# Raw values, squared norm factor on the keys, one accumulator for squares, staged input loads

### Which function is being tuned?

```python
def rmsnorm(x, g):
    y = xf * lax.rsqrt(jnp.mean(xf * xf, axis=-1, keepdims=True) + EPS)
    return (y * g.astype(jnp.float32)).astype(x.dtype)
...
    proj = xn @ w_in                       # xn = rmsnorm(x, norm_mix)
    bg, cg, vc, q, k, v, r, g1 = [proj[..., offs[i]:offs[i + 1]] for i in range(len(SIZES_IN))]
...
    z = (g1 @ w_gate2 + b_gate).astype(jnp.float32)
    logf = (jax.nn.log_sigmoid(z) / GLA_TAU).reshape(b, t, GLA_HEADS, GLA_DK)
    o, s_new = gla_chunked(q, k, v, logf, s0)   # S_t = diag(f_t) S_(t-1) + k_t^T v_t, o_t = q_t S_t
```

### Which lines change?

The values are copied from PSUM as they are, without the factor, two tiles in one instruction; `pe_rcm` goes. The logarithm of the mean square is kept (`lnr`), and the keys are multiplied by the exponential of the gate sum minus it, which is the square of the factor. Squares of both inputs go to one accumulator each, all added on VectorE; GpSimd adds none. ScalarE takes half of the gain multiplications. An input load waits for the one two places before it, the third weight slab waits for block 3, the prefix loads wait for block 14. Tiles of head 1's values fill TensorE between the gates of the first heads; their slabs come earlier, to two units of their own, and are loaded a second time later on.

```diff
     slab(('k', 0), w_k[0], KC, 128)
     slab_v(('v', 0), w_v[0])
-    for key in (('q', 0), ('k', 1), ('q', 1), ('k', 2), ('q', 2), ('k', 3), ('q', 3)):
+    slab(('q', 0), w_q[0], KC, 128)
+    slab_v(('v', 1), w_v[1])
+    for key in (('k', 1), ('q', 1), ('k', 2), ('q', 2), ('k', 3), ('q', 3)):
         slab(key, (w_k if key[0] == 'k' else w_q)[key[1]], KC, 128)
-    slab_v(('v', 1), w_v[1])
     slab_v(('v', 2), w_v[2])
-    slab_v(('v', 'again'), w_v[0])
+    slab_v(('v', 'one'), w_v[1])
     slab_v(('v', 3), w_v[3])
+    slab_v(('v', 'zero'), w_v[0])
...
     def pe_rs():
-        pe.wait_ge(*at('acc1', 13))
-        pe.wait_ge(*at('acc0', 14))
-        pe.wait_ge(*at('sq', 15))
+        pe.wait_ge(*at('acc0', 15))
         for (a, b, own, c0), g in zip(RSP, RS_OF):
-            if own == 7:
-                claim([7], 'rs', 1)
-            for x in (acc1, acc0, sqs[1][:, 1, :]):
-                i_ = mm(BK[own][:, c0:c0 + b - a], onesf[:, :], x[:, a:b], x is acc1, x is not acc1 and x is not acc0)
+            if own == 4:
+                claim([4], 'rs', 1)
+            i_ = mm(BK[own][:, c0:c0 + b - a], onesf[:, :], acc0[:, a:b], True, True)
             if own != 0 and own != 1:
                 i_.then_inc(*up('pe_head', ('rs', g)))
 
-    def pe_rcm():
...
+    def pe_v(wv, h, p, own=None, last=False):
+        tiles = TILES[p:p + 2] if p else TILES[0:1]
+        bk = turn('v', h, p) if own is None else claim([own], 'v', h, p)
+        for i, (c, n) in enumerate(tiles):
+            for k in range(KC):
+                if h > 0 and p == 1 and i == 0 and k % 8 == 0:
+                    pe.wait_ge(*at('slab', index['v', h, k // 8]))
+                i_ = mm(bk[0:n, i * 256:(i + 1) * 256], RA[:, k, c:c + n], wv(k), k == 0, k == KC - 1)
+        i_.then_inc(*up('pe_head', ('v', h, p), *([done_with(('v', h, 0)), done_with(('v', h, 1))] if last else [])))
...
     def pe_heads():
         pe_start()
         wv, wk = halves('v', 0), [slab_tile(('k', 0))]
+        pe_v(wv, 0, 7, 7)
         pe_rs()
-        pe_rcm()
-        rot[0] = 0
-        pe_gate(0, 'm', g1T, NT)
-        pe_v(wv, 0, 7, 9)
-        pe_v(wv, 0, 0, 1, True)
-        rot[0] = 0
+        pe_v(wv, 0, 0, 5, True)
+        pe.wait_ge(*at('slab', index['q', 0]))
+        wq = slab_tile(('q', 0))
+        pe_fm(wq, RA, C3, ('qt', 0), which=(0,), own=(6, 5, 4))
+        pe_gate(0, 'm', g1T, NT, (4, 7, 0))
+        pe_fm(wq, RA, C3, ('qt', 0), ('q', 0), (1, 2), (6, 5, 4))
+        wv = halves('v', 1)
+        pe_v(wv, 1, 1)
         pe_gate(1, 'm', g1T, NT)
-        pe_qmain(0)
-        for h in (1, 2):
-            pe_gate(h + 1, 'm', g1T, NT)
+        pe_v(wv, 1, 3)
+        for h in (1, 2, 3):
             pe.wait_ge(*at('slab', index['k', h]))
             wk.append(slab_tile(('k', h)))
             pe_fm(wk[h], RA, C3, ('kt', h))
+            if h < 3:
+                pe_gate(h + 1, 'm', g1T, NT)
             pe_qmain(h)
-        pe.wait_ge(*at('slab', index['k', 3]))
-        wk.append(slab_tile(('k', 3)))
-        pe_fm(wk[3], RA, C3, ('kt', 3))
-        pe_qmain(3)
...
-        bs = [ROT[rot[0] % 8], ROT[(rot[0] + 1) % 8]]
-        rot[0] += 2
-        pe_sums('rsp', accp, C3P, bs, 'pe_head', [('accp', 14), ('accp', 15)])
-        wv = halves('v', 1)
-        pe_v(wv, 1, 0, 2)
+        bs = [ROT[(rot[0] + i) % 8] for i in range(3)]
+        rot[0] += 3
+        pe_sums('rsp', [accp], C3P, bs, 'pe_head', [('accp', 15)])
+        pe_v(wv, 1, 5)
+        pe_v(wv, 1, 7)
         pe_gate(0, 'p', g1Tp, NP)
...
+    def act_v(h, *ps):
+        for p in ps:
+            act.wait_ge(*at('v', h, p))
+            act.copy(out=v_out(h, p), in_=v_bank(h, p)).then_inc(*up('act_head', ('free', 'v', h, p)))
+    def v_out(h, p):
+        return vt[:, p:p + 2, h * 256:(h + 1) * 256] if p else vt[0:68, 0, h * 256:(h + 1) * 256]
+    def v_bank(h, p):
+        bk = BK[bank['v', h, p]]
+        return bk[:, :].rearrange("p (t v) -> p t v", t=2) if p else bk[0:68, 0:256]
...
     def act_rs():
         for g in range(3):
             act.wait_ge(*at('rs', g))
             if g == 0:
-                out, src = rstd[:, 0:444].rearrange("p (c t) -> p c t", c=3), pa[:, :, 364:512]
+                ln, out = (t[:, 0:444].rearrange("p (c t) -> p c t", c=3) for t in (lnr, rstd))
+                src = pa[:, :, 364:512]
             else:
                 a, b, own, c0 = RSP[g + 2]
-                out, src = rstd[:, a:b], BK[own][:, c0:c0 + b - a]
-            act.activation(out=out, in_=src, func=AF.Ln, scale=1.0 / D, bias=EPS).then_inc(*up('act_head', ('free', 'rs', g)))
+                ln, out, src = lnr[:, a:b], rstd[:, a:b], BK[own][:, c0:c0 + b - a]
+            act.activation(out=ln, in_=src, func=AF.Ln, scale=1.0 / D, bias=EPS).then_inc(*up('act_head', ('free', 'rs', g)))
             act.wait_ge(*at('free', 'rs', g))
-            act.activation(out=out, in_=out, func=AF.Exp, scale=-0.5).then_inc(*up('act_head', ('rstd', g)))
-    def vmain(h):
-        return lambda t: vt[:, t, h * 256:(h + 1) * 256]
+            act.activation(out=out, in_=ln, func=AF.Exp, scale=-0.5).then_inc(*up('act_head', ('rstd', g)))
...
     def act_e1(h):
-        act.wait_ge(*at('scan', h, 'm'))
-        if h > 0:
-            act.wait_ge(*at('free', 'kt', h - 1, 2))
-        act.activation(out=scr[1][:, :], in_=gbuf[h % 2][:, :], func=AF.Exp, scale=1.0 / 16).then_inc(*up('act_head', ('e1', h)))
+        act.wait_ge(*at('m1', h))
+        act.activation(out=scr[1][:, :], in_=scr[1][:, :], func=AF.Exp, scale=1.0).then_inc(*up('act_head', ('e1', h)))
 
     def act_e2(h):
-        if h > 0:
-            act.wait_ge(*at('free', 'qt', h - 1, 2))
-        act.activation(out=scr[2][:, :], in_=gbuf[h % 2][:, :], func=AF.Exp, scale=-1.0 / 16).then_inc(*up('act_head', ('e2', h)))
+        act.wait_ge(*at('m2', h))
+        act.activation(out=scr[2][:, :], in_=scr[2][:, :], func=AF.Exp, scale=-0.5).then_inc(*up('act_head', ('e2', h)))
...
             st, sq = stg[p % 4], sqs[p % 2]
             act.wait_ge(*at('x', 2 * p))
-            if p >= 3:
-                act.wait_ge(*at('acc0', 2 * p - 4))
-                act.wait_ge(*at('acc1', 2 * p - 3))
-            if p == 0:
-                act.activation(out=acc0[:, :], in_=st[:, 0, :], func=AF.Square).then_inc(*up('act_head', ('sq', 0)))
-                act.activation(out=acc1[:, :], in_=st[:, 1, :], func=AF.Square).then_inc(*up('act_head', ('sq', 1)))
-            elif p < 7:
-                act.activation(out=sq[:, :, :], in_=st[:, :, :], func=AF.Square).then_inc(*up('act_head', ('sq', 2 * p), ('sq', 2 * p + 1)))
-            else:
-                act.activation(out=sq[:, 0, :], in_=st[:, 0, :], func=AF.Square).then_inc(*up('act_head', ('sq', 14)))
-                act.wait_ge(*at('x', 15))
-                act.activation(out=sq[:, 1, :], in_=st[:, 1, :], func=AF.Square).then_inc(*up('act_head', ('sq', 15)))
+            act.activation(out=RA[:, 2 * p, :], in_=st[:, 0, :], func=AF.Copy, scale=gains[:, 0, 2 * p:2 * p + 1]).then_inc(*up('act_head', ('xg', 2 * p)))
+            if p >= 2:
+                act.wait_ge(*at('acc0', 2 * p - 4) if p > 2 else at('acc0', 1))
+            act.activation(out=(sq[:, 0, :] if p else acc0[:, :]), in_=st[:, 0, :], func=AF.Square).then_inc(*up('act_head', ('sq', 2 * p)))
+            if p >= 2:
+                act.wait_ge(*at('acc0', 2 * p - 3))
+            act.wait_ge(*at('x', 2 * p + 1))
+            act.activation(out=sq[:, 1, :], in_=st[:, 1, :], func=AF.Square).then_inc(*up('act_head', ('sq', 2 * p + 1)))
+        act.wait_ge(*at('sq', 15))
+        act_v(0, 1, 5)
         act_rs()
-        bk = BK[bank['rcm',]]
-        act.wait_ge(*at('rcm'))
-        act.copy(out=rcol[0:68, 0:1], in_=bk[0:68, 0:1])
-        act.copy(out=rcol[:, 1:9], in_=bk[:, 1:9]).then_inc(*up('act_head', ('free', 'rcm'), ('rcol', 'm')))
-        act_v(0, 'm', TILES, 0, vmain(0), 1, 7)
         act_gate(0, 'm', C3, NT)
...
     def dve_accp(k):
         dve.wait_ge(*at('sqp', k))
-        dve.wait_ge(*at('sqp', 0) if k == 2 else at('accp', k - 2))
-        TT(accp[0][:, :], accp[0][:, :], stgp[k % 8][:, :], ADD).then_inc(*up('dve_head', ('accp', k)))
+        dve.wait_ge(*at('sqp', 0) if k == 1 else at('accp', k - 1))
+        TT(accp[:, :], accp[:, :], stgp[k % 7][:, :], ADD).then_inc(*up('dve_head', ('accp', k)))
...
     def dve_e1(h):
-        dve.wait_ge(*at('e1', h))
-        TT(scr[1][:, :], scr[1][:, :], rstd[:, :], MUL).then_inc(*up('dve_head', ('m1', h)))
+        if h:
+            dve.wait_ge(*at('free', 'kt', h - 1, 2))
+        dve.wait_ge(*at('scan', h, 'm'))
+        STT(scr[1][:, :], gbuf[h % 2][:, :], 1.0 / 16, lnr[:, :], MUL, ALU.subtract).then_inc(*up('dve_head', ('m1', h)))
 
     def dve_e2(h):
-        dve.wait_ge(*at('e2', h))
-        TT(scr[2][:, :], scr[2][:, :], rstd[:, :], MUL).then_inc(*up('dve_head', ('m2', h)))
+        if h:
+            dve.wait_ge(*at('free', 'qt', h - 1, 2))
```

(209 more changed lines are left out.)

81 lines of the change are left out of this document (33 added, 48 removed).

### What does the profiler show before the change?

The page is one execution under the profiler, slowest core; times in us unless marked ns, Lnnn a source line. Parts: engine busy times, 40 slices in busy tenths (PEclk is TensorE's granted clock), DMA queues, the critical chain, the costliest instruction groups (busy, mean ns, idle before and its releaser), DMA issues.

```text
span 1997.8 us, 35594 instructions; the slowest of 8 cores (1982.8 to 1997.8 us)
## 1 busy us (share of the span) xinstructions
PE 1886.2 (94%) x14273; PEld 1222.7 (61%) x14296; DVE 904.5 (45%) x1419; ACT 502.1 (25%) x803; POOL 366.6 (18%) x390
## 2 busy tenths in 40 slices
PE   4989999899999999988999999999899999999995
PEld 2656766577766664544666666666566666666654
DVE  5664335455533334437353333333345444544347
ACT  3653322133202233137202100120122012111043
POOL 3230000121110010000212211221122112222047
PEclk9999999999999999999999999999999999999998
DMA  9665568878869469893697888899698787978415
GB/s 269 131 127 95 120 146 214 179 138 148 159 124 250 81 115 166 137 169 67 105 171 137 155 148 151 145 156 158 121 154 148 130 155 134 161 135 153 85 38 180
DMA packets 59618, 287.61 MB, mean 144 GB/s; under 512 B 6416, under 2 KB 13120, under 8 KB 37312
## 3 DMA queue, kind: packets, MB, share of 16 engines
q0 software_dynamic: 37392, 224.63, 66.1%
q1 hardware_dynamic: 19760, 56.51, 8.7%
q10 hardware_dynamic: 2304, 4.20, 0.6%
HBM read 486.96 MB, written 22.96 MB: 255 GB/s over the span
## 4 chain that ended last, share of the span: by engine, by line
PE 78%; DMA 9%; DVE 6%; issue 4%; ACT 2%; POOL 1%; DVEq 0%; SPq 0%; ACTq 0%; POOLq 0%
PE pa L577 42%; PE pb L577 30%; PE pc L577 3%; PE pd L577 2%; DMA s_ws<-w_fgu 2%; DMA s_ws<-w_fd 2%; DMA s_stg<-x_all 2%; DMA s_s0b<-state_gla 1%; DMA s_ws<-cache_mem_k 1%; DVE s_RH L1752 1%; DVE s_t L1758 1%; DVE s_RH L1758 1%; DVE s_accf L1752 1%; DMA s_ws<-w_xm 1%; DMA s_ws<-w_v 0%
## 5 line engine op out<-in xcount | busy, mean ns | idle before, releaser
L577 PE MATMUL pa<-s_RA,s_ws 128*128 128x364 bf16 (+3 forms) x3984 | 609.9, 310 | 17.3 <-DMA s_ws<-w_k 4.9
L577 PEld LDWEIGHTS pa<-s_RA,s_ws 128*128 128x128 bf16 x3984 | 370.4, 97 | 229.1 <-issue 30.3
L577 PE MATMUL pb<-s_RA,s_ws 128*128 128x364 bf16 (+3 forms) x2320 | 355.8, 310 | 0.0
L577 PEld LDWEIGHTS pb<-s_RA,s_ws 128*128 128x128 bf16 x2320 | 221.2, 97 | 121.2 <-issue 1.1
L577 PE MATMUL pa<-s_RB,s_ws 128*128 128x364 bf16 (+4 forms) x1440 | 231.4, 315 | 6.1 <-DMA s_ws<-w_fd 4.5
L577 PE MATMUL pb<-s_RB,s_ws 128*128 128x364 bf16 (+4 forms) x1440 | 229.9, 314 | 2.0 <-POOL s_RB L2411 1.7
L577 PEld LDWEIGHTS pa<-s_RB,s_ws 128*128 128x128 bf16 x1440 | 138.9, 97 | 87.6 <-issue 9.2
L577 PEld LDWEIGHTS pb<-s_RB,s_ws 128*128 128x128 bf16 x1440 | 139.4, 97 | 81.6 <-issue 3.5
L1752 DVE TENSOR_TENSOR s_gs<-pa,s_rstdf 128x686 f32<-128x686 f32 (+1 forms) x65 | 57.0, 904 | 275.5 <-PE pa L577 269.9
L1758 DVE SCALAR_TENSOR_TENSOR s_cc<-s_gs,s_cf,s_cc 128x1026 f32<-128x1026 f32 (+3 forms) x176 | 137.5, 820 | 70.5 <-ACT s_cc L1667 67.6
L1752 DVE TENSOR_TENSOR s_RH<-pa,s_RH 128x342 f32<-128x342 f32 (+5 forms) x113 | 94.7, 856 | 134.7 <-PE pa L577 134.6
(11 more groups left out here) (400 smaller groups left out, 1920.0 us busy)
## 6 DMA issues: line engine op xcount, KB each, us to landing
s_ws<-w_fgu POOLq DMA_DIRECT2D x65, 1024.0 KB, 11.4
s_ws<-w_fd POOLq DMA_DIRECT2D x32, 1024.0 KB, 10.8
s_ws<-w_xo POOLq DMA_DIRECT2D x16, 1024.0 KB, 17.2
s_ws<-cache_mem_k POOLq DMA_DIRECT2D x16, 1024.0 KB, 11.7
s_ws<-cache_mem_v POOLq DMA_DIRECT2D x16, 1024.0 KB, 12.5
s_ws<-w_conv POOLq DMA_DIRECT2D x24, 512.0 KB, 7.5
s_RH<-x_all SPq DMA_DIRECT2D x16, 546.0 KB, 25.3
s_s0b<-state_gla SPq DMA_DIRECT2D x16, 512.0 KB, 6.7
```

Of the source, the lines that this page charges most:

```text
L577: return pe.matmul(out, lhsT=lhsT, rhs=rhs, start=first, stop=last, skip_group_check=True)
```

### How long did it take before?

| | before |
|---|---|
| median of 3 executions | 2000.63 us (1999.77 to 2006.3) |
| profiled execution, slowest core (span) | 1997.8 us |
| spans of the 8 cores | 1982.8 to 1997.8 us |
| TensorE busy | 1886.2 us (94%) |
| VectorE busy | 904.5 us (45%) |
| ScalarE busy | 502.1 us (25%) |
| GpSimd busy | 366.6 us (18%) |
| VectorE, ScalarE, TensorE in the chain that ended last | 6%, 2%, 78% |
| DMA in that chain | 9% |

### What did the forecast say?

TensorE was taken to bound the kernel, so the change pays only where it idles: 12 us in the first 60 us plus 7 near 131 us less 1 for stalls, 18 us, giving 1982 us, range 1973 to 1992.

### What happened to the run time?

New time over old: 0.9894, so faster.

The changed kernel takes 1981.84 us (median of 4 executions), the kernel before 2003.47 us in the same comparison. The ratio is 0.9894 with a 95% interval of 0.9864 to 0.9925; on 2000.63 us that is 21 us less, 15 to 27 us by the interval. Some executions (here 2251.03 and 2295.78 us, one of each kernel) are in a slower state of the chip; they stand in the medians and not in the ratios. The profiled execution took 1982.69 us, and its eight cores span 1959.6 to 1981.6 us where they spanned 1982.8 to 1997.8 us.

The account below looks back on a forecast made before the run.

Parts of the forecast that it names:

- Shorter sums: First 60 us: summing one accumulator instead of three operands leaves about a third of 5.1 us of ones matmuls, minus 3.4 us.
- The last input block 3 us earlier: First 60 us: with prefix loads and extra slabs held back and no GpSimd additions beside VectorE, some 3 us earlier.
- the filling of the pause before the sums: First 60 us: last value tiles, needing no factor, fill the 6.7 us between last block and ones matmuls, minus 5 us.
- No column: First 60 us: the one-row matmuls and the wait for the column go, minus 1 us.
- Near 131 us: Head 1's values moved ahead return most of 8.7 us of prefix-addition wait, slab wait and slow clock; 7 us counted.
- In-order stalls on VectorE: Eight more prefix additions, about 10 us, fit on VectorE, but in-order stalls may cost 1 or 2 us.
- From 160 us on nothing changes but order, and TensorE stays full: After 160 us: only the order of work changes and TensorE stays full; no gain or loss counted.
- The way to the other side: 60 to 130 us: VectorE's longer queue frees PSUM late in every head, TensorE stalls at 1.2 GHz, 2008 us; chance slower 0.03.

### Why was the prediction right in sum, and where its steps missed?

The main cause of the gain is that TensorE no longer stands idle, or runs at 1.2 GHz, while the last input blocks arrive and while the norm factor is made. As a mean over the cores it was idle 34.1 us up to the first GLA output and is idle 27.6 us now; its mean granted clock from 40 to 80 us was 0.86 and is 0.99. Shorter sums and the missing column make up the rest of the 19 us gained there.

Of the parts that were undone one by one the largest is the raw values, which put value tiles ahead of the sums and remove the column: with the factor back on the values, everything else as changed, the ratio to the kernel before was 0.9960 instead of 0.9894 (1997.7 us where the changed kernel took 1981.84 us), and the reload of the input after the GLA stage came 12.75 us later (the whole change makes it 17.9 us earlier). The single accumulator without GpSimd is next: put back, it costs 9.55 us at that point, about half for the sums of three operands and half for GpSimd beside VectorE. The held-back loads cost 0.85 us, and head 1's tiles as fillers 8.85 us, 32 us for the four together against 17.9, so they overlap: each part that is undone brings back a pause and a slow stretch that another part also fights, and two of the undoing edits carry a wait of their own. Two parts were not undone by themselves: the half of the gain multiplications that went to ScalarE, and the prefix squares that went from GpSimd to VectorE.

The sum. Forecast were 1982 us and 18.6 us of gain; measured were 1981.84 us and 21 us (15 to 27). The sum is right, but partly by luck: one forecast pause was hardly there, two gains and a loss were not forecast, and they offset each other. Up to the first gate 12 us were forecast and 13.2 us came.

Shorter sums, minus 3.4 us: right. From the start of the first to that of the last matmul they took 5.65 us before and take 1.7 us, and the run with three operands and no GpSimd had 5.4 us and lost 4.75 us in all.

The last input block 3 us earlier and the filling of the pause before the sums, minus 5 us: about right together, wrong apart. The prediction took the last block as scaled at 49.66 us and the 6.7 us to the first matmul of the sums as a pause. But 49.66 us is the start of a scaling that took 3.85 us, and TensorE was working in most of that time. Core 3 of the kernel before, VectorE, GpSimd and TensorE:

```profile
49.03 4.54 DVE L1755 TENSOR_SCALAR s_RA<-s_stg,s_cf 128x1092 bf16<-128x1092 f32 x2
...
50.46 2.51 POOL L2379 TENSOR_TENSOR s_acc<-s_acc,s_sqs 128x1092 f32<-128x1092 f32 x1
...
53.72 0.33 PE L577 MATMUL pa<-s_RA,s_wg 128*16 128x364 bf16 x3 [1.85 <-DVE s_RA L1755]
...
56.43 1.33 PE L577 MATMUL pa<-s_acc,s_onesf 128*128 128x148 f32 x4 [0.37 <-DVE s_acc L1752]
```

Two scalings take 4.54 us beside the GpSimd addition, TensorE waits 1.85 us for the last block and only 0.37 us for the last addition. As a mean over the cores TensorE waited 5.9 us for scaled blocks from 20 us on and 0.9 us ahead of the sums; now it waits 2.0 us for blocks and not at all ahead of the sums. The last block is scaled at 47.7 us instead of 53.5 us, 5.7 us earlier and not 3, and the sums, with 3.5 us of value tiles ahead of them, start 3.45 us earlier: 6.95 us for the two terms, where 8 were forecast. Since the block now comes early, the tiles ahead of the sums have something to fill: with the factor back on the values TensorE waited up to 2.2 us for the last addition again.

Of the reasons given for the earlier block, "with prefix loads and extra slabs held back, and no GpSimd additions beside VectorE", the first is not borne out: with all loads issued at once the last block was scaled at 47.9 us, and the time did not move beyond its interval. With the GpSimd additions back it was scaled at 51.6 us, since a VectorE scaling of 0.79 us takes 3.0 us beside a GpSimd addition. That is 3.8 of the 5.7 us; the other 1.9 us were not isolated, and the half of the scalings that ScalarE took over is the candidate.

No column, minus 1 us: the size is too small. The one-row matmuls alone were busy for 2.1 us, and from the last matmul of the sums to the first gate the kernel gained 2.3 us.

What was left out here is the clock. The prediction charged the slow clock only near 130 us; but before the change the granted clock, as a mean over the cores, was 0.86 both from 40 to 60 us and from 60 to 80 us, and it is 0.98 and 1.00 now. A mean of 0.86 is 28% of the time at 1.2 GHz, 11.2 of 40 us, which cost 5.6 us of work; 0.98 and 1.00 cost 0.4 us. The Trainium skill (TensorE: Matmul & The Clock Gate, Part 1) puts it as "the default state is throttled, and activity releases the throttle". The trace agrees: on each core of the kernel before the clock fell first at 38 to 46 us, after waits for scaled blocks (on core 0 1.87 and 1.81 us long, then 1.2 GHz from 44.0 to 50.8 us), and again at 64 to 68 us, behind the sums and the column, and it rose each time while TensorE worked on.

Near 131 us, minus 7 us: the size is about right, the reasons are half wrong. The forecast counted the waits for the last prefix addition and for head 1's value slab and the slow clock behind them. From the prefix sums to the first prefix keys the kernel gained 5.25 us (16.0 us with four value tiles in it before, 12.5 us with five now), and the wait ahead of the sums fell from 3.5 to 2.6 us. The wait of 1.9 us for the value slab is gone. But the wait for the last prefix addition has not gone, as the prediction supposed, with four value tiles (7 us, not 10) moved ahead of it; it is still 2.6 us long, and on six of eight cores a stretch at 1.2 GHz goes with it. The largest item was not in the forecast: with one accumulator the sums of the prefix squares are 6 matmuls instead of 12 and take 2.9 us instead of 6.3 us as a mean over the cores, part of both at 1.2 GHz. With head 1's first tiles put back behind these sums the kernel took 1990.36 us, and TensorE waited not here but between 60 and 80 us, 3.5 us for head 0's keys to leave PSUM and, on six cores, 1.9 to 4.8 us for the next slab. The fillers work there: head 0's last tiles had covered that stretch and moved ahead of the sums, and head 1's took their place.

In-order stalls on VectorE, 1 or 2 us: none from 80 to 120 us, where TensorE is busy 39.7 of 40 us as a mean over the cores, in spite of eight more additions. But what is left of the wait ahead of the prefix sums is a wait for VectorE: on core 0 it ran the last three additions one behind the other, 3.87 us up to 120.86 us, while TensorE stood ready from 118.55 us on.

"From 160 us on nothing changes but order, and TensorE stays full": this step failed. Before the change TensorE came to the sum of the memory squares at 237.7 us and found them ready since 235.5 us (medians of the cores); now it comes at 229.0 us and they are ready at 231.3 us. The last memory block, on the slowest core issued at 216.62 us, needed 13.49 us to land, so TensorE waited 2.7 us there and worked more slowly behind. With only that matmul placed some 3.5 us of work later, the wait vanished and the reload came 5.2 us earlier still (ratio to the kernel before 0.9864 instead of 0.9894, with intervals that overlap).

The way to the other side, VectorE freeing PSUM late in every head and 2008 us, did not happen; it showed in small (3.5 us, once) only when the fillers were taken out.

### What carries over to other kernels?

When a per-row factor may stand on either of two operands that meet in a product, let the one that is ready early go without it: what counts is not the multiplication saved but the matmuls that may then run while the factor is still being made. Before a distance between two events is called a pause, read how long the engine was idle in it: here 6.7 us held 1 us. Price a pause of TensorE with the slow stretch behind it, from the granted clock in the windows on both sides, and not by the wait alone. When work moves ahead of a point, look downstream for the first wait whose loads moved by less; here it took back 3 to 5 of 23 us, and one matmul placed later avoids it.

### What did the runs show of the hardware that was not expected?

A GpSimd addition of two f32 tiles of 128x1092 (2.5 to 3.3 us) held up VectorE to its end: a scaling from SBUF to SBUF of 0.79 us took 3.03 to 3.10 us three times in one stage, an addition 3.59 us instead of 1.29 us. With the same two accumulators and six such additions moved to VectorE, which takes 1.3 us or less for each, VectorE was through with its additions at 50.55 us instead of 54.14 us on core 3.

The last of sixteen input blocks of 546 KB was squared equally early whether the loads were released two at a time or issued as soon as their buffers were free (47.3 and 47.15 us), with slabs of weights and prefix loads queued beside them.
